# First mixer of a two-layer encoder step: order of tiles, gates, output gate, inverse roots and output product rearranged

### What does this kernel compute?

```python
q, k, v, r, g_lr, xp = split_cols(h @ w_in, ...)             # 256,256,512,512,16,512 columns
log_a = log_sigmoid(g_lr @ w_gate_up + b_gate) / 16
# per block of 64 frames, b = cumsum(log_a):
scores = einsum('bhijd,bhjd->bhij', q_i * exp(b_i - b_j), k)   # causal
o = scores @ v + (q * exp(b)) @ S
S = exp(b_end)[..., None] * S + (k * exp(b_end - b)).T @ v
o = rmsnorm(o, gla_norm_g) * silu(r)
pooled = (trailing means of xp over 2/4/8/16 - xp) @ pool_w * pool_scale
y = concat([o, pooled]) @ w_out
x = layernorm(ALPHA * x + y)
```

### Which lines change?

All of it is in layer 0's mixer. The tiles are taken in the order 0, 4 (decode), 1, 2, 3; j is the place, t the tile.

- Loads: the identity is issued first; TensorE waits for each load of x by itself. The gate operands head ScalarE's queue, and LayerNorm's gain and shift are issued later, behind the gates. The head gain is one column of 128 values.
- Gates: all five up-projections run right behind the gate products (banks 5 to 7), and Abs, Exp and Ln are done once, over all tiles.
- TensorE runs projections two places ahead. Each step has four slots, filled by `between`: in places 0 to 2 a column block of place j+2, in places 3 and 4 halves of the output product of earlier places. The carried product of the second chunk now stands behind pooling.
- Output gate: Tanh(r/2) on ScalarE, then (tanh + 1) * r on VectorE; the factor 1/2 goes into the head gain, which ScalarE applies as the scale of its copy.
- Inverse roots of the head norm and of LayerNorm: an integer seed and three Newton steps on VectorE, in place of reciprocal and Sqrt. The mean's 1/128 goes into the squares' scale.
- LayerNorm's two full passes are on VectorE for every tile; GpSimd keeps only the two stores of the pooling state.
- Buffers: three places for qk, v and r, four for xp; the transposed inputs of the output product go into xT.

```diff
+def inverse_root(V, link, y, h, t, mean_square):
+    link(V.tensor_scalar(h, mean_square, EPS, -0.5, ALU.add, ALU.mult))
+    link(V.tensor_scalar(y.bitcast(I32), h.bitcast(I32), -0.5, ROOT_SEED, ALU.mult, ALU.add))
+    for _ in range(3):
+        link(V.tensor_tensor(t, y, y, ALU.mult))
+        link(V.tensor_tensor(t, t, h, ALU.mult))
+        link(V.scalar_tensor_tensor(y, t, 1.5, y, ALU.add, ALU.mult))
...
+class RowNorm:
+    def statistics(self, dve, i, n, src):
...
+        self.link(dve, V.bn_aggr(self.mv[0:n, r, :], self.st[0:n, r, :]))
+        inverse_root(V, lambda ins: self.link(dve, ins), self.rstd[0:n, r:r + 1], ...)
+    def finish(self, dve, i, n, src, dst):
+        self.link(dve, V.scalar_tensor_tensor(src[0:n, :], src[0:n, :], self.mv[0:n, r, 0:1], self.g[0:n, :], ALU.subtract, ALU.mult))
+        V.scalar_tensor_tensor(dst[0:n, :], src[0:n, :], self.rstd[0:n, r:r + 1], self.b[0:n, :], ALU.mult, ALU.add).then_inc(self.done, 1)
...
+    ORDER = [0, 4, 1, 2, 3]
+    OUT_BANKS = [(2, 3), (0, 1), (2, 3), (0, 1), (2, 3)]
...  ScalarE
+            act.wait_ge(p_z, 1)
+            for q in range(2):
+                ins = A.activation(la[:, 2 * q:2 * q + 2, :].rearrange("p t n -> p (t n)"), bank[6 + q][:], ACT.Abs)
...
+            A.activation(la[:, 0:4, :], la[:, 0:4, :], ACT.Exp, scale=-1.0)
+            A.activation(la[:, 0:4, :], la[:, 0:4, :], ACT.Ln, bias=1.0)
...
-                A.activation(er[0:n, :], r[0:n, t % 2, :], ACT.Exp, scale=-1.0).then_inc(a_er, 1)
+                A.activation(er[0:n, :], r[0:n, j % 3, :], ACT.Tanh, scale=0.5).then_inc(a_er, 1)
...
-                act.wait_ge(d_sq, t + 1)
-                A.activation(rs[0:n, :], ssq[0:n, :], ACT.Sqrt).then_inc(a_rs, 1)
...  VectorE
+            def output(j):
+                dve.wait_ge(p_y, j + 1)
+                link(residual(V, lower, upper, t, x_tok, x_tok[:, t, :]))
+                dve.sem_inc(d_y, 1)
+                ln.statistics(dve, j, n, x_tok[:, t, :])
+                ln.finish(dve, j, n, x_tok[:, t, :], x_tok[:, t, :])
...
-                link(V.tensor_scalar(er[0:n, :], er[0:n, :], 1.0, None, ALU.add))
-                link(V.reciprocal(er[0:n, :], er[0:n, :]))
-                V.tensor_tensor(r[0:n, t % 2, :], r[0:n, t % 2, :], er[0:n, :], ALU.mult).then_inc(d_r, 1)
...
+                link(V.scalar_tensor_tensor(r[0:n, j % 3, :], er[0:n, :], 1.0, r[0:n, j % 3, :], ALU.add, ALU.mult))
+                if j >= 3:
+                    output(2 * j - 6)
...              state updates, head norm and head factors
+                if j >= 3:
+                    output(2 * j - 5)
+            output(4)
...  TensorE
-                    pe.wait_ge(x_in, 48)
+                if t % 2 == 0:
+                    pe.wait_ge(x_in[t // 2], 16)
...
+            def project(j, c):
...
+                if j >= 2:
+                    pe.wait_ge(in_sb, max(8, 4 * j + c - 1))
...
+            def between(j, i):
+                if j + 2 < NT:
+                    project(j + 2, i)
+                elif j == 3:
+                    if i == 0:
+                        out_pool(0)
+                    elif i == 1:
+                        out_heads(0)
+                    elif i == 2:
+                        out_pool(1)
+                        out_heads(1)
+                    else:
+                        out_pool(2)
+                else:
+                    if i == 0:
+                        out_heads(2)
+                    elif i == 1:
+                        out_pool(3)
+                    elif i == 2:
+                        out_heads(3)
+                    else:
+                        out_pool(4)
...
+            for c in range(4):
+                project(0, c)
+            project(1, 0)
```

More of the change, by code:

```diff
@@ new lines, in out_half @@
+def out_half(T, lower, upper, t, catT, wo, rows):
+    n = ROWS[t]
+    if t < 4:
+        for h, bank in enumerate((lower, upper)):
+            for k in rows:
+                mm = T.matmul(bank[0:n, :], catT[:, k, 0:n], wo[:, k, h * HALF:(h + 1) * HALF], start=(k == 4), stop=(k == 3))
+    else:
+        for k in rows:
+            for q in range(4):
+                mm = T.matmul(lower[DEC * q:DEC * (q + 1), 0:256], catT[:, k, 0:n], wo[:, k, q * 256:(q + 1) * 256], start=(k == 4), stop=(k == 3))
+    return mm
@@ L299, in even_mixer @@
     GCOL = QK + 2 * VW
-    CH = [(0, 64), (64, 128)]
+    ORDER = [0, 4, 1, 2, 3]
+    PLACE = [ORDER.index(t) for t in range(NT)]
+    NCH = [1 if t == 4 else 2 for t in ORDER]
+    CDONE = [sum(NCH[:j]) for j in range(NT + 1)]
+    OUT_BANKS = [(2, 3), (0, 1), (2, 3), (0, 1), (2, 3)]
     with Stage(nc, "m0_") as ctx:
@@ L340, in even_mixer, with cat @@
         mixT = sb("mixT", [P, 4, P])
[L341 to L345, removed]
+        sq = mixT
+        ln = RowNorm(nc, sb, sem, "mix", 2)
+        def cat(j):
+            return xT[:, :, ORDER[j] * P:ORDER[j] * P + ROWS[ORDER[j]]]
+        x_in, c_in, g_in, up_in, small, ln_in = [sem(f"x_in{i}") for i in range(3)], sem("c_in"), sem("g_in"), sem("up_in"), sem("small"), sem("ln_in")
         w_in = [sem(f"w_in{c}") for c in range(4)]
@@ L454, in _ @@
+            for j in range(2):
+                for c in range(4):
+                    evacuate(j, c)
+            act.wait_ge(d_gn, 1)
+            for j, t in enumerate(ORDER):
+                n = ROWS[t]
+                ahead = j + 2 if j + 2 < NT else None
+                act.wait_ge(d_d, j + 1)
+                if j >= 1:
+                    act.wait_ge(d_st, CDONE[j])
+                    act.wait_ge(p_k2, j)
                 A.activation(e1[:, 0, :, 0:n], dm_[:, :, 0:n], ACT.Exp)
@@ L646, in _ @@
+            pe.wait_ge(d_la, 1)
+            pe.wait_ge(small, 112)
+            for j, t in enumerate(ORDER):
+                n = ROWS[t]
+                nch, w_ = NCH[j], min(64, n)
+                st = state if t < 4 else state_s
+                pe.wait_ge(in_sb, 4 * j + 1)
+                if j >= 1:
+                    pe.wait_ge(d_st, CDONE[j])
                 for m in range(2):
-                    T.matmul(bank[4][:, 256 + m * P:256 + m * P + n], la[0:n, m * P:(m + 1) * P], C("gate_sum")[0:n, 0:n], start=True, stop=True)
```

372 lines of the change are left out of this document (179 added, 193 removed).

### What does the profiler show before the change?

One profiled execution on the slowest core, in us unless ns is written; L12 is line 12 of the kernel. 1 busy time (PEld: TensorE's weight loads), 2 busy tenths in 40 slices (PEclk: granted clock), 3 DMA queues, 4 the chain that ended last, 5 costly groups with the idle time before them and its releaser, 6 DMA issues. The chain is left out here.

```text
span 1352.5 us, 12916 instructions
## 1 busy us (share of the span) xinstructions
PE 1025.7 (76%) x4236; PEld 501.2 (37%) x4236; DVE 439.5 (32%) x1169; ACT 319.3 (24%) x657; POOL 295.4 (22%) x355
## 2 busy tenths in 40 slices
PE   5999998754499988772599888888755999977730
PEld 3444443433233333220355444445332433322310
DVE  0034243334332222225423333344343222222228
ACT  2222133231022221113223431122121222211122
POOL 0001011020123333313701111111001332332207
PEclk9999999857599999986699978897876999999975
DMA  9400001307499999966500035000084999999743
GB/s 345 173 0 1 0 0 73 119 34 287 157 372 410 409 411 410 406 242 236 185 2 6 4 113 232 16 16 16 16 306 164 385 410 410 411 412 384 298 165 149
DMA packets 81943, 276.84 MB, mean 205 GB/s; under 512 B 17370, under 2 KB 21515, under 8 KB 72352
## 3 DMA queue, kind: packets, MB, share of 16 engines
q1 hardware_dynamic: 67424, 253.11, 47.8%
q0 software_dynamic: 10624, 17.93, 3.6%
q10 hardware_dynamic: 3840, 5.07, 1.2%
HBM read 268.10 MB, written 24.72 MB: 216 GB/s over the span
## 5 line engine op out<-in xcount | busy, mean ns | idle before, releaser
L1658 PE MATMUL bank<-l_more,l_e_xT 128*64 128x512 f32 x736 | 173.8, 613 | 30.5 <-DMA l_more<-in_expert_w 30.5
L1614 POOL DMA_INDIRECT y_rows<-l_e_y,l_e_scur x66 | 67.2, 1018 | 319.7 <-DVE l_e_y L1757 294.5
L1751 DVE COPY l_e_hidT<-bank 128x128 f32<-128x128 f32 x66 | 19.2, 291 | 291.0 <-PE bank L1667 291.0
L627 PE MATMUL bank<-shared,m_xT 128*128 128x512 f32 x256 | 112.7, 595 | 0.0
L1677 PE MATMUL bank<-l_more,l_e_hidT 128*64 128x512 f32 x368 | 93.3, 626 | 23.7 <-issue 19.5
L1658 PEld LDWEIGHTS bank<-l_more,l_e_xT 128*64 128x64 f32 x736 | 59.3, 140 | 138.9 <-issue 116.4
L1720 ACT ACTIVATE l_e_up<-bank 64x512 f32<-64x512 f32 x66 | 39.2, 593 | 299.7 <-PE bank L1658 299.7
L999 PE MATMUL bank<-shared 128*128 128x512 f32 (+1 forms) x192 | 80.8, 576 | 1.2 <-PEq L131 1.2
L1658 PE MATMUL bank<-shared,l_e_xT 128*64 128x512 f32 x320 | 76.1, 619 | 6.4 <-DMA shared<-in_expert_w 6.4
L1601 POOL DMA_INDIRECT l_e_xg<-x_rows,l_e_gcur x66 | 69.1, 1047 | 52.5 <-POOL l_e_gcur L1598 52.5
L1647 PE MATMUL bank<-ident,l_e_xg 128*128 128x128 f32 x264 | 50.4, 315 | 27.4 <-DMA l_e_xg<-x_rows,l_e_gcur 27.0
(11 more groups left out here) (326 smaller groups left out, 1363.0 us busy)
## 6 DMA issues: line engine op xcount, KB each, us to landing
l_more<-in_expert_w SPq DMA_DIRECT2D x138, 1024.0 KB, 19.5
shared<-in_expert_w SPq DMA_DIRECT2D x60, 1024.0 KB, 18.5
shared<-in_w_in_even SPq DMA_DIRECT2D x4, 2048.0 KB, 20.3
c_y<-y_rows SPq DMA_DIRECT2D x8, 1024.0 KB, 9.2
m_wo<-in_w_out_even SPq DMA_DIRECT2D x1, 4096.0 KB, 25.9
x_rows<-x_tok SPq DMA_DIRECT2D x8, 512.0 KB, 3.3
shared<-in_w_in_odd SPq DMA_DIRECT2D x2, 2048.0 KB, 15.8
m1a_wo<-in_w_out_odd SPq DMA_DIRECT2D x1, 4096.0 KB, 15.3
```

The costliest lines, as they stand in the source:

```text
L627: mm = T.matmul(bank[c % 2][0:n, :], xT[:, k, t * P:t * P + n], w[c][:, k, :], start=(k == 0), stop=(k == KT - 1))
L1614: nc.gpsimd.indirect_dma_start(out=S.y_rows, out_offset=bass.IndirectOffsetOnAxis(ap=scur[:, j:j + 1].bitcast(U32), axis=0), in_=ysb[:, j, ...
L1658: mm = nc.tensor.matmul(bank[2 + j][SLOTS * h:SLOTS * (h + 1), :], xTs[:, j, q, SLOTS * h:SLOTS * (h + 1)], W.w13(at)[:, :, h, q, :], star ...
```

### How long did it take before?

| | us |
|---|---|
| three runs | 1353.87, 1356.23, 1350.31 |
| median | 1353.87 |
| profiled execution, whole | 1354.31 |
| its span, first to last instruction | 1352.5 |
| TensorE busy | 1025.7 (76%) |
| VectorE busy | 439.5 (32%) |
| ScalarE busy | 319.3 (24%) |
| GpSimd busy | 295.4 (22%) |
| mean granted TensorE clock | 0.882 |

### What did the forecast say?

TensorE bounds full mixer steps, short cross-engine chains and a falling clock the last ones. Head, packed steps, stalls and tail put the next stage at 264.2 in place of 313.2; 48 us off 1354.3 gives 1306, range 1297 to 1319.

### Did it help?

Faster: a run takes 3.6% less time than it did.

The changed kernel runs in 1303.33 us (median of four runs, 1301.88 to 1307.35) against 1353.12 us (1350.31 to 1356.23): a ratio of 0.964, 95% interval 0.9615 to 0.9664. The profiled execution took 1303.89 us with a span of 1302.0; 1306 was forecast.

A forecast was written before the change was run, and what follows sets the result against it.

The forecast's parts named there:

- TensorE's packing: Late mixer steps: filling TensorE's gaps with held-back products removes 41.4 us of idle time and low clock.
- step 0: First mixer step: 8.7 us of own work, four projections of 6.87 and a 1.2 us stall, 37.4 us.
- decode step: Mixer step of the decode tile: 6.5 us of own products plus 27.5 of projections, 34.0 us.
- The stall in step 0: First mixer step: tile 1's projection waits for all four evacuations of the decode tile, 1.2 us.
- The cover of 0.4 us: Tile 2's step: VectorE holds the second carried product until 25.5 us, TensorE arrives at 25.9, so no wait.
- Head: Kernel start: gate products begin at 17.0 us in place of 20.56, 3.6 gained; first projection at 28.5.
- The root: VectorE's inverse root: 11 dependent small instructions take 2.3 us, bounds 1.7 and 3.3.
- An output: VectorE's residual, statistics, inverse root and two full LayerNorm passes for one tile: 8.0 us.
- The stall of the last step: Tile 3's step: TensorE waits for VectorE's q and k chain behind the decode tile's output, 3.4 us, bounds 0 and 6.
- rival A: Last two steps: VectorE becomes the bound and the clock falls; stall 6 to 7 us, total 1316, chance 0.17.
- Table loads: ScalarE in the mixer: four loads a step go if Tanh and Exp share a set; costed at nothing.
- everything shifts as a whole: Behind the mixer's barrier: all later work, experts' transfers included, moves earlier by the mixer's 48 us, its length unchanged.

The follow-up runs named there:

- u_slots: The changed kernel with each tile's output product and LayerNorm back in its own step; router's first transpose at 313.93 us, 313.20 in the kernel before.
- u_chain: The changed kernel with the exponential output gate and the head norm's root by reciprocal and Sqrt put back; router's first transpose at 264.48 us.
- the repetition: The changed kernel executed again without any edit, six executions; median 1305.23 us, ratio 0.9653 against the kernel before.
- u_root: The changed kernel with only the head norm's root put back to reciprocal on VectorE and Sqrt on ScalarE; router's first transpose at 262.71 us.
- best: The changed kernel with the decode tile's LayerNorm behind the last step's q and k chain and its projection in bank 2; 1305.81 us, ratio 0.9638.
- best2: As best, but tile 1's LayerNorm goes between the two state updates of the last step; 1303.11 us, ratio 0.9634 against the kernel before.

### Why was the prediction right?

**Bound and mechanism.** TensorE's packing was named as what pays. `u_slots` shows that it is needed: with the output work back in its own steps nothing is left of the gain. `u_chain` shows that the shorter chains are not: with the old gate form and head root all of it is left. That tile order, early gates and the moved LayerNorm passes are worth little by themselves is argued, not shown.

**Steps.** Forecast and measured in the change's profile: step 0 37.4 and 37.97, decode step 34.0 and 35.50, tile 1 37.3 and 37.03, tile 2 34.3 and 33.84, tile 3 40.7 and 42.1 (210.22 to the end of its head transposes at 252.33). The decode step was mis-sized by one term: its own products were put at 6.5 us from half-clock rows and take 8.0 (35.50 less four projections of 6.87). The stall in step 0 was put at 1.2 and is 1.5 (evacuations of 0.6, not 0.5). The cover of 0.4 us in the step of tile 2 held.

**Head.** The gate products were forecast at 17.0 and start at 17.32, the first projection at 28.5 and starts at 29.52. Inside it terms offset each other: x is there at 7.48, not 9.2; the up-projections take 2.5, not 3.2; and the lower clock makes the last 24 transposes 4.66 us, where the sum had 3.8 (12.7 to 16.5), and the gate products 8.98, where it had 7.4. Against the repetition it costs 2.1 and 1.5 us there. The first four projections, put at 27.5, take 29.36.

**VectorE's chains.** The root was put at 2.3 us: it runs from 170.72 to 172.90 for the heads and from 195.34 to 197.46 in LayerNorm, 2.2 us.

```profile
170.72 0.17 DVE L298 TENSOR_SCALAR m_rh<-m_ssq 128x4 f32<-128x4 f32 x1
...
172.90 1.13 DVE L622 SCALAR_TENSOR_TENSOR m_co<-bank,m_rs,m_r 128x128 f32<-128x128 f32 x4
...
192.35 1.28 DVE L289 SCALAR_TENSOR_TENSOR x_tok<-x_tok,bank 128x512 f32<-128x512 f32 x2 [5.68 <-PE bank L339]
...
195.34 0.15 DVE L298 TENSOR_SCALAR m_mix_half<-m_mix_mv 128x1 f32<-128x1 f32 x1
...
197.46 1.29 DVE L329 SCALAR_TENSOR_TENSOR x_tok<-x_tok,m_mix_mv,m_mix_g 128x1024 f32<-128x1024 f32 x1
198.79 1.28 DVE L330 SCALAR_TENSOR_TENSOR x_tok<-x_tok,m_mix_rstd,m_mix_b 128x1024 f32<-128x1024 f32 x1
```

An output is 7.7 us against 8.0. The stall of the last step stands where it was put, 2.8 us against 3.4. Behind it the clock fell, rival A's second half, but the price was 1.6 to 1.8 us instead of 7: from the products with q and k to those with the values it took 9.75 us in the change and 9.55 in the repetition, against 7.95 in the step of tile 1, and from the products with the values on it ran at full speed again, after dense work:

```profile
220.91 1.32 PE L746 MATMUL bank<-m_q,m_e 128*128 128x256 f32 x4 [2.78 <-DVEq L596]
222.03 0.64 PE L750 MATMUL bank<-ident,m_e 128*128 128x128 f32 x2
222.45 8.37 PE L339 MATMUL bank<-m_wo,m_xT 128*128 128x512 f32 x16
```

The Trainium skill (TensorE: Matmul & The Clock Gate, HAM oscillation), cited with A, says that waits between bursts bring the lower clock back. The traces agree as far as this place goes: the wait of 2.8 us was followed by the fall in all four profiles that have it, one of 1.7 us in neither of two. They also show falls without a wait, and waits without a fall (last section).

**Table loads.** They were costed at nothing. One is left in the steps, at 68.83 us from Ln back to Exp, none between Exp and Tanh. The Trainium skill (ScalarE: Activation LUTs, Table sets), cited there, lists tanh in the set of exp, and the trace agrees. `u_root` has one load ahead of each head root (199.92 us, 1.28, the root right behind it at 201.22), and is faster there. By the Trainium skill's 2.66 us for each switch (ScalarE: Activation LUTs, What ACT_TABLE_LOAD costs) that root would come some 1.4 us later, an estimate, and its step would be longer than with VectorE's root. The trace does not agree: 1.30 us lie between the start of the load and that of the root, and the step is 2.6 to 2.8 us shorter.

**The step that failed: "everything shifts as a whole".** 49.0 and 47.8 us were worked out, 48 taken. The mixer gave 43.5 us in the profile of record and 49.2 in the repetition, and the stretch behind it 6.9 and 1.1. Over all 14 profiles here that stretch takes 1034.2 to 1045.7 us, 1036.4 to 1041.1 in the four kernels with the old order, and it does not go with the mixer's length. The same 3328 TensorE instructions are busy in it for 767.1 us in the change, 772.2 before, and 765.9 to 776.4 over all. One piece can be seen: the last expert's products behind a wait for its weights, first in the kernel before, then in the change.

```profile
599.36 6.61 PE L1658 MATMUL bank<-l_more,l_e_xT 128*64 128x512 f32 x16 [3.91 <-DMA l_more<-in_expert_w]
...
608.47 3.43 PE L1677 MATMUL bank<-l_more,l_e_hidT 128*64 128x512 f32 x8 [2.11 <-DVE l_e_hid L1747]
```

```profile
554.72 3.65 PE L1739 MATMUL bank<-l_more,l_e_xT 128*64 128x512 f32 x16 [3.84 <-DMA l_more<-in_expert_w]
...
560.86 1.94 PE L1758 MATMUL bank<-l_more,l_e_hidT 128*64 128x512 f32 x8 [2.11 <-DVE l_e_hid L1828]
```

After gaps of 3.91 and 3.84 us the same products take 6.61 and 3.65 us, and the next eight 3.43 and 1.94: 4.5 us of the 6.9, by a clock that fell in one execution and not in the other (granted 0.67 from 599.36 to 608.47 us, 1.00 from 554.72 to 560.86). The other profiles have the same wait, of 2.81 to 4.18 us, and in 12 of all 14 the products behind it are slow (5.01 to 6.61 us); the change's own profile is one of the two exceptions. That the forecast of 1306 lies 2 us from the profiled 1303.89 is thus partly luck. The mixer was 5.5 us longer than worked out: 2.9 by the start of step 0, 0.6 in step 0, 1.5 in the decode step and 1.4 in the last step, less 0.9 elsewhere. And 6.9 us of time were missing behind it. The repetition has the mixer of the sum (263.96 against 264.2), but also by offsets: a head 2.6 us shorter than forecast to the start of step 0, and steps that are longer. Its rest is as before (1040.0 and 1041.1).

**What stays open.** Why the head starts slow in some executions and not in others, and why the decode step loses clock exactly in the versions without the stall ahead of it. What the rest of the 6.9 us is made of was not followed up. Tile order and early gates were not taken out of the change one at a time, nor was LayerNorm put back on GpSimd in it.

### What carries over to other kernels?

When one engine is full in most steps and starved in the last ones, hold its independent products back for the last steps before shortening any chain: `u_slots` lost the whole 44 us, and two old chains put back lost nothing. In the old order, where nothing covers them, the same chains count: the tanh form gave 6.6 us there. A named wait is not a cost until the next one behind it is worked out: early gates took away 7.6 us of waiting in the decode step, shortened the steps by 4.0 us, and gave that back ahead of step 0. Differences of a few us between kernels need the stretch they concern read in more than one profile, for the same kernel's mixer moved by 5.7 us at an unchanged total time.

### What did the runs show of the hardware?

The clock falls also without a gap. In `best` TensorE was busy without a break from 60 to 200 us, and the projection behind the decode tile's 32 x 32 products took 9.33 in place of 7.0 us:

```profile
100.00:120.00 20.00, 20.00 (x68) 10.63 (x67) 2.82 (x12) 2.24 (x5) 0.00 (x0) 0.89 0.00 0
```

The first four projections, behind the five up-projections with 17 rows and a wait of 0.75 us ahead of these, took 27.7 us in five of the nine profiles of the table and 29.4 in four. That narrow products are the cause is not shown.

Nor does the length of a gap settle it. The 2.8 us wait of the last step brought a fall in four profiles of four, one of 1.7 us in none of two. The wait for the last expert's weights brought one in 12 profiles of 14: behind 2.81 us and behind 4.18 us, but not behind 3.49 (`best2`) and 3.84 us (the change).

VectorE's small instructions of the inverse root (128 x 1 and 128 x 4) follow each other every 0.20 us when each waits for the one before, 11 of them in 2.2 us. A table load on ScalarE took 1.28 us, with the next instruction 1.30 us behind its start, and was hidden where it could start before its input was ready. A reciprocal of 128 x 512 took 3.35 us, the product of the same size 0.69.
